# A transformer block with MLA, state-space mixer and cross attention: moving a tile's projection into the attention, weight casts into FFN1, and the first queries beside the scans

## The diff under test

1. The first tile's projection, cross attention and FFN2 norm become steps (`p2_steps`, `f2_steps`) behind attention units; the last attention tile's norm (`om_steps(ORD[3])`) is put off into FFN2's first tile. The other tiles' work in FFN2 is cut into the same finer steps, four of them per FFN tile in place of two.
2. FFN2's weights are cast in 40 pieces, one behind each of six stores of FFN1's tiles 0 to 6, in place of 16 pieces at the start of the attention. The first three weight slots of FFN2 are loaded during the last attention tile.
3. The first tile's queries run beside the first four scans; the first scan's matmuls go ahead of them.

Tiles in the memory are laid out anew so that nothing overlaps.

```diff
+    def p2_steps(i):
+        out = [("wo", i, d) for d in range(8)] + [("xsq", i, 6), ("xsq", i, 7), ("xss", i), GAP, ("xrs", i)]
+        out += [("xh", i, k) for k in range(4)]
+        for a, b in ((0, 1), (2, 3)):
+            out += [("xq", i, a), ("xq", i, b), ("xqs", i, a), ("xqss", i, a), ("xqs", i, b), ("xqr", i, a), ("xqx", i, a), ("xqss", i, b),
+                    GAP, ("xqr", i, b), ("xqx", i, b)]
+        for h in range(4):
+            out += [("xs", i, h), GAP, ("xe", i, h), GAP, ("xpv", i, h), GAP, ("xr", i, h)]
+        return out + [("xo", i, d) for d in range(8)]
+
+    def f2_steps(i, n):
+        return [("f2sq", i, k, k + n) for k in range(0, 8, n)] + [("f2ss", i), ("f2rs", i)] + [("fh", i, k) for k in range(4)]
...
-    BESIDE += [GAP] * (166 - len(BESIDE)) + om_steps(2) + qp_steps(0)
-    BESIDE += [GAP] * (293 - len(BESIDE)) + om_steps(3)
+    BESIDE += [GAP] * (166 - len(BESIDE)) + om_steps(2) + qp_steps(0) + p2_steps(0)
+    BESIDE += [GAP] * (294 - len(BESIDE)) + om_steps(3) + f2_steps(0, 2)
...
+    def beside_of(i):
+        return (om_steps(ORD[3]) if i == 0 else []) + (p2_steps(i + 1) if i < 3 else [])
...
 pe_prog (ScalarE and VectorE alike)
+        pe_ssm_z(pe, 0)
         for step_ in qp_steps(ORD[0]):
             pe_beside(pe, ring_b, step_)
         after(pe, "A")
-        pe_ssm_z(pe, 0)
+        pe.wait_ge(*dve_made.ge("Qr", ORD[0], 3))
...
         pe_attn(pe)
-        for _ in pe_pre2(pe, 0):
-            pass
-        for _ in pe_fnorm2(pe, 0):
-            pass
-        for m in range(4):
-            pe_ffn(pe, 8 + m, pe_pre2(pe, m + 1) if m < 3 else None, pe_fnorm2(pe, m + 1) if m < 3 else None, 2)
+        for i in range(4):
+            pe_ffn(pe, 8 + i, run(pe_beside, pe, ring_bd, beside_of(i)), run(pe_beside, pe, ring_bd, f2_steps(i + 1, 4)) if i < 3 else None, 4)
...
 dve_prog
-        for step_ in qp_steps(ORD[0]):
-            dve_beside(dve, ring_b, step_)
+        dve_beside(dve, ring_b, ("rope", ORD[0]))
         after(dve, "A")
...
         for q4 in range(4):
             dve_ssm_scan(dve, 0, q4)
+            dve_beside(dve, ring_b, ("Q", ORD[0], q4))
...
 pool_post, called for each tile c of FFN1
+            if st in ("cqst", "krst", "ust", "knst", "vst", "rkst") and c < 7:
+                step(w2)
...
 pool_prog
-        pool.wait_ge(*dma("Vv1").ge("all"))
-        for q in range(8):
-            pool_w2(pool, q)
+    def w2_pieces(pool):
+        cols = 8 * DFF // 16
+        for q in range(16):
+            for src, dst in ((W["ffn2_wg"], WgB[1]), (W["ffn2_wu"], WuB[1])):
+                pool.dma_start(out=dst[:, q * cols:(q + 1) * cols], in_=src[:, q * cols:(q + 1) * cols]).then_inc(*dma("w2").inc("all"))
+                yield
+            if q % 2:
+                d = q // 2
+                pool.dma_start(out=WdB[1][:, d, :, :], in_=W["ffn2_wd"][:, d, :, :]).then_inc(*dma("w2").inc("all"))
+                yield
...
 sp_prog, during the attention
+        sp_pre2(sp, 0)
         sp_ym(sp, 2)
+        sp.wait_ge(*dma("w2").ge("all"))
+        for g in range(3):
+            sp_gu(sp, 8, g)
         sp_ym(sp, 3)
         sp_ym(sp, 0)
...
 sp_pre2, the loads of a tile's input
         sp.dma_start(out=xs_d[m % 2], in_=x1D[:, :, own]).then_inc(*dma("xs_d%d" % (m % 2)).inc(m))
+        sp.wait_ge(*dma("ymst").ge(ORD[m]))
+        sp.wait_ge(*dma("ysst").ge(ORD[m]))
         if m > 0:
-            sp.wait_ge(*pe_made.ge("wo", m - 1, 7))
+            sp.wait_ge(*pe_made.ge("xo", m - 1, 7))
```

More of the change, by code:

```diff
@@ L368, in build @@
     krA = A.alloc([128, T], BF16)
+    sp_R1 = A.sp
     w_uq = A.alloc([128, 3, 1024], BF16)
@@ L375, in build @@
     Qr_0 = A.alloc([128, 4, 512], BF16)
+    sp_R2 = A.sp
     posc = A.alloc([128, 512], I32)
@@ L378, in build @@
     cs_c = A.alloc([128, 512], F32)
+    udo_1 = A.alloc([128, 8, L, 16], BF16)
+    sp_R2e = A.sp
     rkA = A.alloc([128, 32, 4], F32)
-    udo_1 = A.alloc([128, 8, L, 16], BF16)
+    amask = A.alloc([128, 8, 128], BF16)
+    sq1b = A.alloc([128, 1, 512], BF16)
     assert A.sp <= sp_X
@@ L409, in build @@
     Vv1 = A.alloc([128, 16, 512], BF16)
-    amask = A.alloc([128, 8, 128], BF16)
     PT_c = A.alloc([128, 6, 512], BF16)
@@ L413, in build @@
     ymla_0 = A.alloc([128, 4, 512], F32)
-    ymn = A.alloc([128, 4, 512], BF16)
     Qn_1 = A.alloc([128, 4, 512], BF16)
     Qr_1 = A.alloc([128, 4, 512], BF16)
+    ymn = A.alloc([128, 4, 512], BF16)
     sq_om = A.alloc([128, 4, 512], BF16)
@@ L422, in build @@
     sq_g = A.alloc([128, 4, 512], BF16)
+    sp_PT = A.sp
     yn = A.alloc([128, 4, 512], BF16)
-    sp_Ge = A.sp
     r2_g = A.alloc([128, 512], F32)
+    sp_qx = A.sp
     assert A.sp <= sp_Y
@@ L438, in build @@
     xs_d = [A.alloc([128, 8, 512], F32)]
-    assert A.sp <= sp_Ge
+    assert A.sp <= sp_PT
+    A.sp = sp_PT
+    PT_d = A.alloc([128, 6, 512], BF16)
+    assert A.sp <= sp_qx
+    qx = A.alloc([128, 4, 512], BF16)
+    assert A.sp <= sp_Y
+    A.sp = sp_R1
+    ycat = A.alloc([128, 8, 512], BF16)
+    ox = ycat[:, 0:4, :]
+    r2_d = A.alloc([128, 512], F32)
+    rden_d = A.alloc([128, 512], F32)
+    sq1 = [A.alloc([128, 1, 512], BF16), sq1b]
+    assert A.sp <= sp_Q0
+    A.sp = sp_R2
+    hbfx = A.alloc([128, 8, 512], BF16)
+    sq_d = hbfx
+    rstd_d = A.alloc([128, 512], F32)
+    assert A.sp <= sp_R2e
+    A.sp = sp_K1
+    wgs_d = A.alloc([128, 3, 8, 256], BF16)
+    silt_d = A.alloc([128, 2, 512], F32)
+    actT_d = A.alloc([128, NF, 512], BF16)
+    A.sp = sp_K1 + 40 * 1024
+    hbf_d = A.alloc([128, 8, 512], BF16)
     A.sp = sp_X
+    wus_d = A.alloc([128, 3, 8, 256], BF16)
     xs_d.append(A.alloc([128, 8, 512], F32))
[L442 to L448, removed]
-    assert A.sp <= sp_G
[L450 to L459, removed]
+    wds_d = A.alloc([128, 3, NF, 128], BF16)
+    assert A.sp <= sp_G
     ring_f = Ring([0, 1, 2, 3])
@@ L525, in om_steps, with run @@
         return [("osq", m)] + [GAP] * 5 + [("oss", m), GAP, ("ors", m), ("ymn", m, 0), ("ymn", m, 1)]
+    def p2_steps(i):
[9 more added lines that the diff above has]
+        return [("f2sq", i, k, k + n) for k in range(0, 8, n)] + [("f2ss", i), ("f2rs", i)] + [("fh", i, k) for k in range(4)]
     BESIDE = qp_steps(2) + gl_steps(0) + gl_steps(1)
     BESIDE += [GAP] * (70 - len(BESIDE)) + om_steps(1) + qp_steps(3) + gl_steps(2) + gl_steps(3) + [("wload",)]
-    BESIDE += [GAP] * (166 - len(BESIDE)) + om_steps(2) + qp_steps(0)
-    BESIDE += [GAP] * (293 - len(BESIDE)) + om_steps(3)
+    BESIDE += [GAP] * (166 - len(BESIDE)) + om_steps(2) + qp_steps(0) + p2_steps(0)
+    assert len(BESIDE) <= 294
+    BESIDE += [GAP] * (294 - len(BESIDE)) + om_steps(3) + f2_steps(0, 2)
     assert len(BESIDE) <= NU
     PRE = [("xload", 0), ("fnorm", 0)] + [("fh", k) for k in range(4)]
-    PRE2 = [("load", 0)] + [("wo", d) for d in range(8)] + [("xan", 0)] + [("xh", k) for k in range(4)]
-    PRE2 += [("xq", h) for h in range(4)] + [("xatt", h) for h in range(4)] + [("xo", d) for d in range(8)]
+    def run(beside, e, ring, steps):
+        for st in steps:
+            beside(e, ring, st)
+            yield
+    def beside_of(i):
+        return (om_steps(ORD[3]) if i == 0 else []) + (p2_steps(i + 1) if i < 3 else [])
     def step(gen, n=1):
@@ L768, in pe_beside, with pe_p2 @@
             pe_ones(pe, ring, sq_om, 4, "om", *a)
+        else:
+            pe_p2(pe, ring, st, *a)
+    def pe_p2(pe, ring, st, *a):
+        if st == "wo":
+            m, d = a
+            p = take(pe, ring, "wo", m, d)
+            if d == 0:
+                pe.wait_ge(*dma("ycat_m").ge(m))
+                pe.wait_ge(*dma("ycat_s").ge(m))
+                if m == 0:
+                    pe.wait_ge(*dma("w_o").ge(0))
+            pe_group(pe, p, [(w_o[:, k, d * 128:(d + 1) * 128], ycat[:, k, :]) for k in range(8)], "wo", m, d)
+        elif st == "xss":
+            pe_sumsq(pe, ring, sq_d, 8, 512, [128] * 8, "xan", *a)
+        elif st == "xq":
+            m, h = a
+            p = take(pe, ring, "xq", m, h)
+            pe.wait_ge(*dve_made.ge("xh", m, 7))
+            if m == 0 and h == 0:
+                pe.wait_ge(*dma("w_xq").ge(0))
+            pe_group(pe, p, [(w_xq[:, k, h * 128:(h + 1) * 128], hbfx[:, k, :]) for k in range(8)], "xq", m, h)
+        elif st == "xqss":
+            pe_sumsq(pe, ring, sq1[a[1] % 2], 1, 512, [128], "xqn", *a)
+        elif st == "xs":
+            m, h = a
+            pe.wait_ge(*dve_made.ge("qx", m, h))
+            for j in range(2):
+                p = take(pe, ring, "xs", m, h, j)
+                pe.matmul(p, lhsT=mK[:, h, j * 128:(j + 1) * 128], rhs=qx[:, h, :], start=True, stop=True).then_inc(
+                    *pe_made.inc("xs", m, h, j))
+        elif st == "xpv":
+            m, h = a
+            po = take(pe, ring, "xpv", m, h)
+            pd = take(pe, ring, "xden", m, h)
+            for j in range(2):
+                sl = (8 * m + 2 * h + j) % 6
+                pe.wait_ge(*act_made.ge("xP", m, h, j))
```

(192 more changed lines are left out.)

47 lines of the change are left out of this document (removed).

## The computation

```python
x = x + 0.5 * swiglu(rms_norm(x, ffn1_norm), ...)          # FFN1, D = 1024, D_FF = 2752
proj = rms_norm(x, mix_norm) @ w_in                         # c_q, c_kv, k_r, u
y_mla = mla_mixer(c_q, c_kv, k_r, ...)                      # causal attention, 4 heads
y_ssm = s5_mixer(u, ...)                                    # complex linear scan, GELU, GLU
y = concat([rms_norm(y_mla, ...), rms_norm(y_ssm, ...)])
x = x + y @ w_o
x = x + memory_cross_attention(rms_norm(x, xattn_norm), mem, ...)   # 256 memory tokens, 4 heads
x = x + 0.5 * swiglu(rms_norm(x, ffn2_norm), ...)           # FFN2
```

## Where the time went without the edit

| | |
|---|---|
| time, median of 3 | 2985.91 us (2978.43 to 3300.79) |
| the profiled execution | 3008.1 us, span of its slowest core 3006.5 us |
| PE / PEld busy | 2341.2 us (78%) / 1037.4 us |
| VectorE / ScalarE / GpSimd busy | 1073.0 / 987.2 / 111.9 us |
| chain that ended last | PE 62%, DVE 14%, ACT 10%, issue 7%, DMA 5% |

### One profiled run, no edit

How to read it: one execution, slowest core, us unless ns; L and a number is a source line. 1 busy time by engine, 2 the same in 40 slices (tenths; PEclk the granted TensorE clock), 3 DMA queues, 4 the chain that set the end, 5 groups by cost and what they waited for, 6 DMA issues and landing times.

```text
span 3006.5 us, 35227 instructions; the slowest of 8 cores (2953.9 to 3006.5 us)
## 1 busy us (share of the span) xinstructions
PE 2341.2 (78%) x11633; PEld 1037.4 (35%) x11828; DVE 1073.0 (36%) x2259; ACT 987.2 (33%) x1516; POOL 111.9 (4%) x132
## 2 busy tenths in 40 slices
PE   3646899899998999999546575788467977967998
PEld 1223344344343444444224232334123333423343
DVE  1677443434334424241469232322222212222111
ACT  2322332323242323232310264677234205114110
POOL 0000000000000000000000110100000000000000
PEclk9878999999999999999757787899779989988887
DMA  9986444444443534433262697040402252341242
GB/s 210 205 174 159 139 137 147 153 144 152 151 160 106 180 114 154 140 111 117 89 203 86 116 115 110 16 71 1 140 0 90 69 176 77 115 142 66 90 165 76
DMA packets 129982, 365.96 MB, mean 122 GB/s; under 512 B 35856, under 2 KB 50448, under 8 KB 124944
## 3 DMA queue, kind: packets, MB, share of 16 engines
q1 hardware_dynamic: 102608, 271.35, 27.3%
q0 software_dynamic: 24256, 76.62, 14.0%
q10 hardware_dynamic: 2944, 15.73, 1.5%
HBM read 341.32 MB, written 84.48 MB: 142 GB/s over the span
## 4 chain that ended last, share of the span: by engine, by line
PE 62%; DVE 14%; ACT 10%; issue 7%; DMA 5%; DVEq 1%; POOL 0%; ACTq 0%; SPq 0%; another core or an unknown queue 0%; POOLq 0%
PE pb L577 35%; PE pb L605 16%; ACT arena L920 3%; PE pb L571 3%; DVE arena L1252 2%; PE pb L809 2%; PE pb L810 2%; DMA ysD<-arena 2%; PE pb L792 2%; DMA arena<-ysD 1%; PE pb L791 1%; DMA arena<-xT 1%; ACT L928 1%; ACT arena L943 1%; DVE arena L1491 1%
## 5 line engine op out<-in xcount | busy, mean ns | idle before, releaser
L577 PE MATMUL pb<-arena 128*128 128x512 bf16 (+1 forms) x5698 | 1361.7, 398 | 209.1 <-DMA arena<-ysD 67.0
L577 PEld LDWEIGHTS pb<-arena 128*128 128x128 bf16 (+1 forms) x5808 | 587.5, 102 | 960.3 <-issue 404.9
L605 PE MATMUL pb<-arena 128*128 128x512 bf16 (+1 forms) x2065 | 493.7, 392 | 4.4 <-issue 1.9
L1300 DVE TENSOR_TENSOR arena<-pb,arena 128x512 bf16<-128x512 f32 (+1 forms) x264 | 181.9, 690 | 694.4 <-PE pb L577 417.6
L943 ACT ACTIVATE arena<-pb 128x512 f32<-128x512 f32 (+1 forms) x264 | 156.1, 596 | 726.5 <-PE pb L577 624.3
L605 PEld LDWEIGHTS pb<-arena 128*128 128x128 bf16 x2112 | 203.7, 100 | 296.4 <-issue 119.1
L1227 ACT ACTIVATE arena<-pb,arena 128x512 bf16<-128x512 f32 (+3 forms) x320 | 192.1, 620 | 104.8 <-PE pb L792 96.1
L1252 DVE SCALAR_TENSOR_TENSOR arena<-arena 128x512 bf16<-128x512 f32 (+1 forms) x272 | 180.3, 713 | 116.4 <-ACT arena L931 79.9
L571 PE MATMUL pb<-arena 128*128 128x512 bf16 (+2 forms) x280 | 88.5, 433 | 161.3 <-ACT arena L920 148.3
L1305 DVE SCALAR_TENSOR_TENSOR arena<-pb,arena 128x512 f32<-128x512 f32 x96 | 66.4, 691 | 397.5 <-PE pb L605 396.5
L809 PE MATMUL pb<-arena 128*128 128x512 bf16 (+3 forms) x308 | 114.1, 370 | 117.7 <-DVE arena L1767 59.9
(11 more groups left out here) (199 smaller groups left out, 1506.6 us busy)
## 6 DMA issues: line engine op xcount, KB each, us to landing
arena<-WdB SPq DMA_DIRECT2D x88, 704.0 KB, 5.2
arena<-WgB SPq DMA_DIRECT2D x110, 512.0 KB, 5.1
arena<-WuB SPq DMA_DIRECT2D x110, 512.0 KB, 6.1
arena<-xT SPq DMA_DIRECT2D x8, 2048.0 KB, 14.8
x1D<-arena POOLq DMA_DIRECT2D x8, 1024.0 KB, 10.2
arena<-x1D SPq DMA_DIRECT2D x4, 2048.0 KB, 13.7
outT<-arena POOLq DMA_DIRECT2D x4, 2048.0 KB, 7.5
arena<-ffn_wd POOLq DMA_DIRECT2D x8, 704.0 KB, 12.1
```

Source lines behind the costliest of these rows:

```text
L577: x = pe.matmul(out, lhsT=lhsT, rhs=rhs, start=i == 0, stop=i == n - 1)
L605: x = pe.matmul(po, lhsT=wds[0:fsz(f), s, f, :], rhs=actT[0:fsz(f), f, :], start=f == 0, stop=f == NF - 1)
L1300: dve.tensor_tensor(out=actT[0:fs, f, :], in0=psum[ring.bank("up", p, f)][0:fs, :], in1=silt[0:fs, f % 2, :], op=ALU.mult).then_inc(*dve_m ...
```

## A guess before measuring

TensorE was taken to carry the kernel except where idle between stages: 2986 - 85 - 40 - 45 - 35 + 15 = 2796, put at 2805 us for the clock, between 2730 and 2890.

## On the chip

Change in run time: -2.6%.

The changed kernel took 2900 and 2918 us, against 2978 to 2986 us; the ratio is 0.9742 (95% interval 0.9693 to 0.9792), so it is 2.6% faster, about 77 us. The forecast had been 2805 us. Measured again on another chip the ratio was 0.9837 (0.9744 to 0.9929), a gain of between 0.7 and 2.6%.

The account below looks back on a forecast made before the run.

Parts of the forecast that it names:

- the first tile's work: Behind the attention: 123 us of serial work moves between attention units, costs 38 us there, net gain 85 us.
- the queries: Ahead of the mixer, 1472.5 to 1531.3 us: beside the scans only VectorE's part stays, 40 us gained.
- the casts: FFN2's weight casts leave 1750 to 1850 us and the stretch ahead: 45 us gained, 15 us charged in FFN1.
- the finer steps: In FFN2 and the cross attention: other work between a square and its sum, PE's wait 29.6 us; 35 us gained.
- the clock: In a busier FFN2 the clock may give some back: 2805 us said in place of the sum 2796.
- ScalarE has the room: Among the attention units: ScalarE, busy 76 of 100 us, can take the first tile's steps, 172 matmuls costing 38 us.
- PE busy 61 us where the DMA queues are full: From 1750 to 1850 us: PE busy 60.96 against 88.73 later; removing the casts returns 28 us, some 20 ahead.
- The slots in FFN1: In FFN1: three weight slots should cover most of the delay from the casts sharing it; 15 us charged.
- VectorE's steps: Beside the scans: VectorE's part of the first queries stays on the path, estimated at 20 us.
- the wait for the input stays: In FFN2: the wait for the tile's input stays, since the steps still ask for it at once.

## Review

### Why the prediction was wrong: 77 us gained, 181 forecast

The direction was right; four of the sizes were not. The forecast gave 85 us to the first tile's work, 40 to the queries, 30 net to the casts and 35 to the finer steps, and took 9 off for the clock, 181 in all; the stages (medians over the cores) show 38, 21, 3 and 9.5. The largest part of what is missing, 47 us, is in the first tile's work: its steps cost 29 us more than forecast among the attention units, and FFN2's first tile grew by 20.

**The main cause of the gain is that the first tile's projection, cross attention and norm no longer stand alone behind the attention: 38 us of the 73.** From the end of the attention to the end of FFN2's first tile the time fell from 310.8 to 205.4 us, while the attention paid 67.0 us for the steps (408.9 us without them, 475.9 with them): 38 us net. The prediction took 123 us off, the length of that serial stretch, and put 38 on, the busy time of its 172 matmuls. Both terms were mis-sized.
- The steps cost 67 us in the attention and not 38. The 172 matmuls are 37 us at 0.216 us each. On one core TensorE was busy 132 of the last 172 us of the attention, where the same units without the steps had taken 105 us with 90 busy: 42 us more of work and 25 more of waiting. It waited 6.4 us for the tile's input, and 16.6 us for the mask multiplies behind ScalarE where the kernel before had 5.9. ScalarE's program has a unit's exponentials (L1276) behind a step's square (L1229), and the square waits for an addition on VectorE (L1769), however idle ScalarE is on average:

```profile
2022.56 0.63 ACT L1229 ACTIVATE arena<-arena 128x512 bf16<-128x512 f32 x1 [1.71 <-DVE arena L1769]
2023.10 0.67 ACT L1276 ACTIVATE arena<-pb,arena 128x512 bf16<-128x512 f32 x1
```

  "ScalarE has the room" (76 of 100 us busy) read an average.
- FFN2's first tile became 20 us longer (184 us on one core before, 205 after), which the sum had at nothing. TensorE waits 19.8 us in it for the next tile's input. The cause is the norm of the last attention tile, which the change put off into this tile: SyncE issues the loads behind that norm's store, at 2194.6 us, where the kernel before issued them in the serial stretch. It is not the missing stretch: with the first tile's work behind the attention again, and the norm still put off, the stretch was back, the DMA share in it was 0.00, and TensorE waited 19.6 us all the same. TensorE ran dry about 2189 us, and the attention's last product was done by 2176, so loads issued then, landing 14 us later, would take most of this wait away; that is an estimate from these times, and no run tried it.
- More than half of the gain did not need the overlap. With the work behind the attention again, but its input loaded ahead, in fine steps, and with the last attention tile's norm put off, it took 83 us in place of 123, and the kernel took 2921 to 2944 us; from the attention's end to the first tile's end that is 22 us less than before (289.1 and 310.8 us). Moving it into the attention then saves 84 us and costs 67.

**Casts: 30 us net forecast, 3 measured.** The forecast took 45 us off the attention and put 15 on FFN1. With the old 16 large casts put back into the attention its stage took 503.8 us, with 40 pieces in the same place 483.9, with the casts in FFN1 475.9. So cutting gives 20 us and moving only 8, and moving costs 24.5 us in FFN1 (1431.6 to 1456.1 us; one core lost 29 us to weight loads). Moving was a loss: the kernel with 40 pieces kept in the attention took 2890 to 2898 us, the changed one 2900 to 2923 and once 2963. The step that failed is the reading of "PE busy 61 us where the DMA queues are full" as the price of full queues. What that stretch showed was mainly one store behind large pieces: VectorE waited 32 to 40 us for a 512 KB store before it could reuse the tile, and 11 to 13 us with small pieces in queues just as full. The slots in FFN1 cover less than was assumed, and unevenly: with casts there the eight cores ended FFN1 between 1441 and 1478 us, without them between 1428 and 1437 in the same kernel, and between 1423 and 1448 in the kernel before. In the other four kernels with the casts there the first and the last core were 38 to 58 us apart. The metric takes the slowest.

The Trainium skill, in DMA: Bandwidth & Descriptors (Queues, rings and completion order), says that each DMA engine takes turns between the queues it has work for, a whole packet at a time. The traces agree in part. With large pieces the casts' queue had 2832 packets for 17.6 MB at the start of the attention, with small ones 6288 for the same bytes, so the large ones make longer turns, and the store for which VectorE waits landed in 46.8 and 26.4 us (3.2 us with no casts). But a third store, 60 us later with the large pieces and 38 with the small, went the other way, 16.1 and 31.0 us, so what else set these delays stays open.

**Queries: 40 us forecast, 20.6 measured** (244.4 to 223.8 us; with them put back ahead of the scans 244.4 again). The step that failed is the reading of a row: the chain's first piece of line 1272, at 1472.5 us, was taken as the start of the queries. The line is that of a helper which the last FFN1 tile's key rotation uses too. The timeline of VectorE before shows both:

```profile
1472.53 0.68 DVE L1272 SCALAR_TENSOR_TENSOR arena<-arena 64x512 f32<-64x512 f32 x1
...
1498.46 0.43 DVE L1713 CAST arena<-arena 128x512 f32<-128x512 int32 x1
...
1501.24 0.69 DVE L1272 SCALAR_TENSOR_TENSOR arena<-arena 128x512 f32<-128x512 f32 x1
...
1530.57 0.68 DVE L1731 TENSOR_TENSOR arena<-arena 128x512 bf16<-128x512 f32 x1
```

The 64-row instruction belongs to the keys; the queries run from 1498.5 to 1531.3 us, 33 us. That much earlier the first scan's matmuls start, and the scans then take 12.5 us longer (147.3 to 159.8 us). VectorE's steps, which stay on the path, were estimated at 20 us; with 12.5 that term was too high.

**Finer steps in FFN2: 35 us forecast, 9.5 measured** (207.9 to 202.1 and 206.9 to 203.2 us). The waits for squares went, and others came. TensorE's waits (us in total, times, longest) from 2180 to 2800 us in the changed kernel:

```profile
PE pb L616 <- DMA arena<-ysD: 59.9, 3, 20.5
PE pb L848 <- ACT arena L1252: 16.2, 8, 3.9
PE pb L616 <- DVE arena L1786: 13.4, 3, 4.7
PE pb L616 <- DVE arena L1299: 13.1, 3, 4.5
PE pb L839 <- DVE arena L1299: 12.0, 3, 4.0
```

and the rest of its waits in the kernel before, from 2250 to 2910 us, beside 39.8 us for the tile's input and the 29.6 us for squares:

```profile
PE pb L842 <- DVE arena L1425: 16.8, 6, 2.8
PE pb L847 <- ACT arena L1141: 8.7, 9, 2.0
PE pb L848 <- ACT arena L1141: 6.5, 3, 2.2
PE pb L577 <- DVE arena L1252: 3.5, 3, 1.2
```

The step that failed is to take a wait that goes as time that is gained. Without the input's, the waits were 65 us before and 55 now, the 9.5 us of the stages. The squares' 29.6 us are gone; the waits for exponentials (15.2 and 16.2 us) and for the output product (16.8 and 13.4) hardly changed; those for norms grew from 3.5 to 25 us. The other 5 us of the forecast had no row. ScalarE is part of this: with one fine step between FFN2's own activations (L985) it turns to another kind of function more often, and each turn is a table load of 1.28 us. Two of them stand ahead of this norm (L970), for which TensorE waited 4.0 us:

```profile
2466.75 1.28 ACT L985 ACT_TABLE_LOAD   x1
2468.05 0.60 ACT L985 ACTIVATE arena<-pb 128x512 f32<-128x512 f32 x1
2468.66 1.28 ACT L970 ACT_TABLE_LOAD   x1
2469.96 0.69 ACT L970 ACTIVATE arena<-pb,arena 128x512 f32<-128x512 f32 x1
```

FFN2's first three tiles have 80 such loads where the kernel before had 37, and ScalarE is 50 us busier in all (1037 and 987 us). What this costs by itself no run measured. With coarse steps put back the three tiles were 19 us longer, so the fine steps are worth something in the new kernel, but little against the old one. That the wait for the input stays, 20 us a tile, came as said for the second and third tile; in the first, where there had been none, it is new.

The 9 us that the forecast allowed for a lower clock are not seen: the granted clock in FFN2's second tile was 0.90 before and after, and its last tile took 115.9 us in both (medians).

### What to carry to other kernels

A gap that is filled is worth its length less what the filling costs where it goes, and both have to be read in dependent steps, not in busy time: 37 us of matmuls cost 67 us among the attention's units, though ScalarE looked a quarter idle. When a step is put off, look at what stands behind it in an engine's program: a norm that was put off held back the next tile's loads for 20 us. Finer steps also make ScalarE change its function more often. Before moving a bulk transfer out of a stage, cut it up where it stands: the wait came from one store behind large pieces, cutting them up gave 20 us of the 28, and moving it put the cost onto weight streams whose delay differed by core. Where a row's line is a helper's, tell its users apart by the shapes before taking a start time from it.

### What the runs showed of the hardware

With the same bytes of casts queued and the DMA queues equally full, three 512 KB stores on another queue landed in 46.8, 24.7 and 16.1 us beside pieces of 1376 KB, and in 26.4, 27.0 and 31.0 us beside pieces of 344 KB (one core each, on two chips); with no casts such stores took 3.2 us. An activation table load took 1.283 us, and interleaving FFN2 in finer steps raised their number from 147 to 191 a core. FFN1's end varied by 37 to 58 us from core to core in five kernels whose casts ran beside its weight streams, and by 9, 19 and 26 us in three kernels without.
